# Hymba step on eight cores: order of the first loads, staging buffers, turns of the second stage, rows of the low queries, exponentials by bank

### Which function is being tuned?

```python
xn = rms_norm(h, norm_w[l])
rq, rf, ri, rg, aq, ak, av, ag = jnp.split(jnp.einsum('btd,de->bte', xn, w_in[l]), ...)
# HGRN2: forget gates from rf; S_t = diag(f_t) S_{t-1} + (1 - f_t) i_t^T, o_t = S_t^T q_t
o_rec, S_new = hgrn2_scan(rec_heads(rq), rec_heads(k_in), rec_heads(ri), rec_heads(log_f), S0)
y_rec = rms_norm(o_rec, hgrn_norm_w[l]) * jax.nn.silu(rg)
# differential attention over meta tokens, prompt, and (samples) 8192 cached rows found by page_table
s = jnp.einsum('bqhcd,bkhcd->bhcqk', qi, kf) * scale
p = jax.nn.softmax(jnp.where(mask, s, -jnp.inf), axis=-1)
a = p[:, :, 0] - lam * p[:, :, 1]
o_att = jnp.einsum('bhqk,bkhv->bqhv', a, vf)
y_att = rms_norm(o_att, subln_w[l]) * (1.0 - lam_init) * jax.nn.silu(ag)
out = jnp.einsum('bte,ed->btd', jnp.concatenate([y_rec, y_att], axis=-1), w_out[l])
return h + out, S_new, k_new, v_new          # followed by a final rms_norm
```

### What was edited?

- The three small loads (parameters, core constants, page table) are issued ahead of the own columns, and the first weights in one run; row indices of the page table are made first, so that the gathers start then. Staging buffers: eight instead of six.
- At the start all engines take the second weight before the first group's squares; TensorE runs an input round ahead of that group's norm.
- In the second stage the cache tiles are reduced in two portions, each after its half turn; the tiles of values per group become 5, 6, 6, 8, 7; the sample's softmax is spread over one turn. ScalarE takes five copies out of PSUM from VectorE.
- The low parts of the queries go to 128 rows, with zeros in the 64 rows of the other component.
- The meta keys stand behind the own keys, and each of the four banks of scores has one exponential. The difference is left unnormalized (p1 minus a factor times p2, one pass), and the norm's epsilon is scaled instead, through one more small matmul.

The diff, cut:

```diff
-V_STEPS = {("2", 2): 5, ("2", 3): 5, ("2", 4): 5, ("2", 5): 8, ("2", 6): 9}
+V_STEPS = {("2", 2): 5, ("2", 3): 6, ("2", 4): 6, ("2", 5): 8, ("2", 6): 7}
...
-STAGES = 6
+STAGES = 8
...
-    return [(P * n, P, n) for n in range(PRE // P)] + [(PRE + META + P * u, P, 15 + u) for u in range(t + 1)] + [(PRE, META, 14)]
+    return [(P * n, P, n) for n in range(PRE // P)] + [(PRE + P * u, P, 15 + u) for u in range(t + 1)] + [(PRE + P * (t + 1), META, 14)]
...
-QL = sb("QL", [P, H, NQ], F16)
+QL = sb("QL", [P, HC, NQ], F16)
...
-    part = (it[:, 0], it[:, 1], zt[:, 0:2], zt[:, 2:4])[b - 2]
+    part = (it[:, 0], it[:, 1], zt[:, 0:2], zt[:, 2:4], et, vt)[b - 2]
...
+    def d_turn():
         pe.wait_ge(d_mx, 1)
         pe.transpose(PS[0:HC, 7, 16:16 + P], dsm[:, 0:HC], ident).then_inc(d_tr, 1)
+
+    def d_spread():
         pe.wait_ge(d_dg, 1)
         pe.matmul(PS[:, 7, 160:160 + HC], ones[0:HC, :], dsm[0:HC, 16:16 + HC], start=True, stop=True).then_inc(d_bc, 1)
...
     own_forget_rounds()
+    round_("i", "own", 0)
     square_sums(1)
-    for t in range(3):
-        round_("i", "own", t)
-
     turn_meta()
+    round_("i", "own", 1)
+    round_("i", "own", 2)
+
     for g in range(NBLK):
...
-            d_softmax()
+            d_turn()
         if g < 5:
             level(2 * g)
+        if g == MAXIMUM_AT + 1:
+            d_spread()
         round_("K", g, 1)
-        if g == MAXIMUM_AT + 1:
-            d_sums()
         if g < 4:
             level(2 * g + 1)
         round_("V", g, 0)
+        if g == MAXIMUM_AT + 1:
+            d_sums()
         if g == 5:
...
-        rows = slice(64 * c, 64 * c + 64)
         qs = slice(1 + P * t, 1 + P * t + P)
         hh = 2 * h + c
 
         def block(out, first, w, start=True):
             pe.matmul(out, Q2[:, hh, qs], K2[:, hh, first:first + w], start=start, stop=False, skip_group_check=True)
-            return pe.matmul(out, QL[rows, h, qs], K2[rows, hh, first:first + w], start=False, stop=True, skip_group_check=True)
+            return pe.matmul(out, QL[:, hh, qs], K2[:, hh, first:first + w], start=False, stop=True, skip_group_check=True)
 
...
+            pe.wait_ge(ql_clear, 1)
...
-        pe.matmul(PS[:, 4, P:P + NQ], ones[:, :], ssum[:, 0:NQ], start=True, stop=True).then_inc(e_ss, 1)
+        pe.matmul(PS[:, 4, P:P + NQ], ones[:, :], qbc[:, 0:NQ], start=True, stop=False, skip_group_check=True)
+        pe.matmul(PS[:, 4, P:P + NQ], ones[:, :], epsd[:, h % 2, :], start=False, stop=True, skip_group_check=True).then_inc(e_ss, 1)
...
+        else:
+            act.wait_ge(w_lo, STAGES)
...
         act.activation(wT[0:r, m % 2, :], gate_z(m), ACT.Exp).then_inc(w_done, 1)
+
+    def keep_outputs(pair):
+
+        act.wait_ge(o_full, pair + 1)
+        act.activation(RQ[:, 2 * pair:2 * pair + 2, 1:], PS[:, 6, :].rearrange("p (u t) -> p u t", u=2), ACT.Copy).then_inc(o_ev, 1)
+
+    def keep_decayed():
+
+        for t in range(2):
+            act.wait_ge(kd_full, t + 1)
+            act.activation(Am[:, t * G:(t + 1) * G], PS[:, 4 + t, :], ACT.Copy).then_inc(kd_ev, 1)
+        act.wait_ge(os_ev, 1)
+        act.activation(RQ[:, :, 0:1], dsm[:, 48:52].unsqueeze(2), ACT.Copy).then_inc(o_ev, 1)
 
     def recurrence_scales(pair):
...
-
+    for q in range(WTILES):
+        weight(1, q)
+    squares(1)
+    scales(1)
+    gate_exp()
     act.wait_ge(lam_in, 1)
     act.activation(lamt[:, 2:4], lamt[:, 0:2], ACT.Exp)
     act.activation(lbt, lbt, ACT.Exp).then_inc(lam_e, 1)
-    squares(1)
-    weight(1, 0)
-    weight(1, 1)
-    scales(1)
-    weight(1, 2)
     high(1)
-    weight(1, 3)
-    gate_exp()
...
+            if g == 5:
+                keep_outputs(j)
+        if g == 5:
+            keep_decayed()
 
...
-        act.activation(dst[:, PRE:PRE + META], PS[:, 4, 0:META], ACT.Exp, bias=b, scale=0.125,
-                       accum_out=sums[:, c, 7:8]).then_inc(p_meta, 1)
-        for k in range(NBLK):
-            e = act.activation(dst[:, BLK * k:BLK * k + BLK], PS[:, k // 2, BLK * (k % 2):BLK * (k % 2) + BLK], ACT.Exp,
-                               bias=b, scale=0.125, accum_out=sums[:, c, k:k + 1])
-            if k % 2:
-                e.then_inc(p_bank, 1)
-        w = P * (t + 1)
-        act.activation(dst[:, PRE + META:PRE + META + w], PS[:, 3, BLK:BLK + w], ACT.Exp, bias=b, scale=0.125,
-                       accum_out=sums[:, c, 8:9]).then_inc(p_bank, 1)
+        act.activation(dst[:, PRE + w:PRE + w + META], PS[:, 4, 0:META], ACT.Exp, bias=b, scale=0.125,
+                       accum_out=sums[:, c, 4:5]).then_inc(p_meta, 1)
+        for k in range(4):
+            v = G if k < 3 else BLK + w
+            act.activation(dst[:, G * k:G * k + v], PS[:, k, 0:v], ACT.Exp, bias=b, scale=0.125,
+                           accum_out=sums[:, c, k:k + 1]).then_inc(p_bank, 1)
 
     def turned(s, part):
...
-            e = ve.tensor_tensor(QL[rows, :, :], QT[rows, :, :], Q2[rows, c::2, :], ALU.subtract)
+            e = ve.tensor_tensor(QL[rows, c::2, :], QT[rows, :, :], Q2[rows, c::2, :], ALU.subtract)
...
-
+    ve.tensor_scalar(pg[:, :], pg[:, :], float(PT2), core[:, C_ROW:C_ROW + 1], ALU.mult, ALU.add).then_inc(idx_made, 1)
...
     weight(0, 3)
+    for q in range(WTILES):
+        weight(1, q)
+    evict_own_z()
+    add_squares(1)
+    lam = par[:, PR_LAM:PR_END].rearrange("p (a d) -> p a d", a=4)
+    link(ve.tensor_tensor(lam[:, 0:3:2, :], lam[:, 0:3:2, :], lam[:, 1:4:2, :], ALU.mult))
+    link(ve.tensor_reduce(lamt[:, 0:2], lam[:, 0:3:2, :], X, ALU.add))
+    ve.tensor_tensor(lbt, par[:, PR_LB:PR_LB + H], par[:, PR_LB:PR_LB + H], ALU.subtract).then_inc(lam_in, 1)
+    keep_meta()
+    normed(1)
...
-    weight(1, 0)
-    weight(1, 1)
-    normed(1)
+    low(1)
+    own_forget()
     ve.wait_ge(cst_in, 16)
     ve.tensor_copy(identb[:, :], ident)
...
-    low(1)
-    evict_own_z()
-    weight(1, 3)
-    keep_meta()
-    own_forget()
     keep_bound()
...
+    def step(l):
+        if l <= LEVELS:
+            pick(l)
+            if l + 1 <= LEVELS:
+                products(l + 1)
+
     for g in range(NBLK):
-        for l in (2 * g, 2 * g + 1):
-            low_keys(g, l % 2)
-            if l <= LEVELS:
-                pick(l)
-                if l + 1 <= LEVELS:
-                    products(l + 1)
-        gathered(("2", g))
-        if g == MAXIMUM_AT:
-
-            ve.wait_ge(red, TILES)
-            ve.tensor_reduce(dsm[:, 0:HC], sc[:, :, :].rearrange("p t h -> p h t"), X, ALU.max).then_inc(d_mx, 1)
+        tiles = list(STEP_TILES["2", g])
+        softmax = g == MAXIMUM_AT + 1
+        low_keys(g, 0)
+        if softmax:
+
             ve.wait_ge(d_tr, 1)
             link(ve.tensor_reduce(dsm[0:HC, 8:9], PS[0:HC, 7, 16:16 + P], X, ALU.max))
...
             ve.tensor_tensor(sc[:, :, :], sc[:, :, :], dsm[:, 24:24 + HC].unsqueeze(1).to_broadcast([P, 2 * TILES + 1, HC]), ALU.subtract).then_inc(d_sub, 1)
+        elif len(tiles) > 1:
+            for j in tiles[:len(tiles) // 2]:
+                reduce_tile(j)
+        low_keys(g, 1)
+        if softmax:
             ve.wait_ge(d_exp, 1)
...
+        step(2 * g + 1)
+        if softmax:
             ve.wait_ge(d_sum, 1)
             w = dsm[:, 40:48]
...
-        if g == 5:
-            for pair in range(2):
-                ve.wait_ge(o_full, pair + 1)
-                ve.tensor_copy(RQ[:, 2 * pair:2 * pair + 2, 1:], PS[:, 6, :].rearrange("p (u t) -> p u t", u=2)).then_inc(o_ev, 1)
-            for t in range(2):
-                ve.wait_ge(kd_full, t + 1)
-                ve.wait_ge(o_full, 2)
-                ve.tensor_copy(Am[:, t * G:(t + 1) * G], PS[:, 4 + t, :]).then_inc(kd_ev, 1)
-            ve.tensor_copy(RQ[:, :, 0:1], dsm[:, 48:52].unsqueeze(2)).then_inc(o_ev, 1)
+        for j in (tiles if softmax else tiles[len(tiles) // 2:]):
+            reduce_tile(j)
+        if g == MAXIMUM_AT:
+
+            ve.wait_ge(red, TILES)
+            ve.tensor_reduce(dsm[:, 0:HC], sc[:, :, :].rearrange("p t h -> p h t"), X, ALU.max).then_inc(d_mx, 1)
         if g == 6:
             ve.wait_ge(sn, 1)
...
-            a3 = asm.rearrange("p (c b) -> p c b", c=2)
-            link(ve.tensor_tensor(a3, sums2[:, s % 2], core[:, C_BLOCK:C_BLOCK + 9].unsqueeze(1).to_broadcast([P, 2, 9]), ALU.mult))
+            a3 = asm[:, 0:10].rearrange("p (c b) -> p c b", c=2)
+            link(ve.tensor_tensor(a3, sums2[:, s % 2], bankw.unsqueeze(1).to_broadcast([P, 2, 5]), ALU.mult))
             link(ve.tensor_reduce(asl[:, 0:2], a3, X, ALU.add))
-            link(ve.reciprocal(arw[:, 0:2], asl[:, 0:2]))
-            link(ve.tensor_scalar_mul(arw[:, 1:2], arw[:, 1:2], nlam))
+            link(ve.reciprocal(arw[:, 1:2], asl[:, 1:2]))
+            link(ve.tensor_scalar(arw[:, 0:1], arw[:, 1:2], asl[:, 0:1], nlam, ALU.mult, ALU.mult))
         a, b = (0, SPLIT) if part == 0 else (SPLIT, PRE + META + P * (t + 1))
         p1, p2 = Pw[s % 3][:, a:b], Pw[s % 3][:, KEYS + a:KEYS + b]
```

(97 more changed lines are left out.)

### Where does the old version spend its time?

The page is one execution under the profiler, slowest core; times in us unless marked ns, Lnnn a source line. Parts: engine busy times, 40 slices in busy tenths (PEclk is TensorE's granted clock), DMA queues, the critical chain, the costliest instruction groups (busy, mean ns, idle before and its releaser), DMA issues.

```text
span 729.0 us, 9544 instructions; the slowest of 8 cores (723.3 to 729.0 us)
## 1 busy us (share of the span) xinstructions
PE 616.9 (85%) x3691; PEld 393.6 (54%) x3691; DVE 504.7 (69%) x873; ACT 300.9 (41%) x656; POOL 99.3 (14%) x78
## 2 busy tenths in 40 slices
PE   0649799899999899879789969999594799998895
PEld 0424365447475365454658647667462356664784
DVE  1781976993949985950987777877758478888532
ACT  3541356754546644550011101111031477978531
POOL 0100000210101110200411302223211012322000
PEclk9979999989999999999999979999796559999998
DMA  8653142644463543570415506255614201111101
GB/s 268 211 156 121 54 124 92 200 147 150 121 198 89 182 138 105 147 226 12 126 58 166 173 1 203 85 177 183 192 34 143 84 0 53 51 36 53 59 1 58
DMA packets 22079, 85.22 MB, mean 117 GB/s; under 512 B 2561, under 2 KB 4225, under 8 KB 19346
## 3 DMA queue, kind: packets, MB, share of 16 engines
q1 hardware_dynamic: 12818, 51.05, 22.8%
q0 software_dynamic: 9216, 33.56, 14.6%
HBM read 73.52 MB, written 11.09 MB: 116 GB/s over the span
## 4 chain that ended last, share of the span: by engine, by line
PE 52%; DVE 30%; ACT 8%; issue 6%; DMA 3%; SPq 1%; DVEq 0%; ACTq 0%
PE PS L415 32%; DVE xo_all L1375 4%; DVE ring L1361 3%; PE PS L766 3%; PE PS L794 3%; DVE W_all L1215 3%; PE PS L713 2%; PE PS L532 2%; PE PS L712 2%; DVE sc L1362 2%; PE PS L432 2%; ACT region L872 2%; ACT ring L1115 1%; DVE dsm L1616 1%; DMA pg<-pages 1%
## 5 line engine op out<-in xcount | busy, mean ns | idle before, releaser
L415 PE MATMUL PS<-W_all,xb 128*128 128x512 f16 x1008 | 229.2, 386 | 0.0
L415 PEld LDWEIGHTS PS<-W_all,xb 128*128 128x128 f16 x1008 | 100.4, 100 | 119.8 <-issue 8.7
L1709 POOL DMA_INDIRECT ring<-kcache,pg x32 | 39.6, 1237 | 347.3 <-DVE sc L1362 314.8
L415 PE MATMUL PS<-xb,W_all 128*128 128x256 f16 x672 | 77.0, 276 | 0.0
L415 PEld LDWEIGHTS PS<-xb,W_all 128*128 128x128 f16 x672 | 66.5, 99 | 9.4
L1375 DVE SCALAR_TENSOR_TENSOR xo_all<-ring,sc,xo_all 128x128 f32<-128x128 f32 x248 | 67.9, 346 | 5.3 <-DMA ring<-vcache,pg 2.1
L910 ACT ACTIVATE region<-PS 64x512 f16<-64x512 f32 (+1 forms) x36 | 19.7, 548 | 87.9 <-PE PS L415 87.7
L415 PE MATMUL PS<-xo_all,W_all 128*128 128x257 f16 (+1 forms) x480 | 55.7, 277 | 0.0
L1709 POOL DMA_INDIRECT ring<-vcache,pg x32 | 35.5, 1108 | 129.5 <-DVE xo_all L1375 84.7
L712 PE MATMUL PS<-region,Q 128*128 128x512 f16 (+3 forms) x104 | 35.5, 342 | 20.2 <-ACT xb L1112 11.3
L415 PEld LDWEIGHTS PS<-xo_all,W_all 128*128 128x128 f16 x480 | 47.2, 99 | 9.2 <-issue 1.3
(11 more groups left out here) (263 smaller groups left out, 925.5 us busy)
## 6 DMA issues: line engine op xcount, KB each, us to landing
wst<-wall SPq DMA_DIRECT2D x36, 512.0 KB, 4.9
region<-xg SPq DMA_DIRECT2D x7, 1024.0 KB, 7.2
x_halves_scratch<-xb SPq DMA_DIRECT2D x7, 1024.0 KB, 8.7
xb<-x_halves_scratch SPq DMA_DIRECT2D x7, 1024.0 KB, 9.7
region<-wall SPq DMA_DIRECT2D x4, 512.0 KB, 10.9
region<-xg_own SPq DMA_DIRECT2D x2, 546.0 KB, 4.2
gate_scratch<-region SPq DMA_DIRECT2D x2, 514.0 KB
region<-xg_own SPq DMA_DIRECT2D x1, 1028.0 KB, 7.6
```

The lines of the kernel that those rows point to most:

```text
L415: mm = pe.matmul(out, lhsT, rhs, start=(k == 0), stop=(k == 3 * DC - 1), skip_group_check=True)
L1709: pool.indirect_dma_start(out=tile_of(j), out_offset=None, in_=src, in_offset=bass.IndirectOffsetOnAxis(ap=pg[:, u:u + 1], axis=0)).then_i ...
```

### How fast was the old version?

| | |
|---|---|
| median of 3 runs | 731.48 us (728.74 to 792.37) |
| the profiled execution, time and span | 730.75 us, 729.0 us |
| spans of the 8 cores | 723.3 to 729.0 us |
| TensorE matmuls busy | 616.9 us (85%) |
| VectorE busy | 504.7 us (69%) |
| ScalarE busy | 300.9 us (41%) |
| chain that ended last, by engine | PE 52%, DVE 30%, ACT 8%, issue 6%, DMA 3% |
| a projection round of 24 matmuls, 512 columns, in the chain at 154.46 us | 5.18 us |

### Faster or slower?

Faster: a run takes 8.0% less time than it did.

The changed kernel takes 671.77 us (670.36 to 672.32, 4 runs) against 730.81 us of the kernel before; the ratio is 0.9198, 95% interval 0.917 to 0.9226. Some executions of every kernel here, as the one of 792.37 us before, are slower on the cores of one die or of both, and only the others are compared, run with run, or core with core on the other die.

What follows compares the result with a forecast made beforehand. Each stage was taken as bound differently: page table at the start, VectorE's value tiles in the second stage, the score turn's chain in attention. 9 + 12 + 17 = 38 us, from 731.5 to 693 us, range 675 to 712.

Steps and rivals of the forecast that it cites:

- The second stage: 500 to 570 us: splitting value tiles and moving five evictions to ScalarE wins 12 of TensorE's 21.7 us idle.
- The start: Start of the kernel: small loads first and eight staging buffers win 4 + 8 us, less 3 for page gathers.
- The 4 us for the earlier sums: Start: with small loads first, the squares already there are summed some 4 us sooner.
- The gap of 11.3 us: Start, TensorE from 40.6 to 51.9 us: with eight staging buffers most of it goes, counted as 8 us.
- 3 us were taken off for page gathers: Start: gathers now start early and share the DMA engines with the weights, a loss of 3 us.
- Attention: Attention stage: 1.1 us off each 7.1 us score turn, 16 turns, 17 us.
- the exponentials: Attention turn: whole-bank exponentials drop one fixed cost, some 0.2 us, for each of two banks.
- the queue ahead of them: Attention turn: whole-bank exponentials also drop the queue in front of them; no separate size given.
- the dropped pass of VectorE: Attention: one VectorE pass per half step goes too; no separate size given within 1.1 us a turn.
- That 64 rows leave the weight load exposed, and full rows hide it: Attention scores: 512-column matmuls cost 0.32 us against a projection's 0.216; full rows should save 0.2 us a bank.
- The tail: End of the kernel, after attention: hardly changes.
- The way to the other side: Gathers cancel the start's gain, finer turns hold up banks, attention saves 0.3 us a turn: near 735 us; no separate chance.

### Why was the prediction wrong in size, though right in direction?

The kernel was forecast at 693 us, between 675 and 712, and takes 671.8. The main cause of the gain is that TensorE waits far less for VectorE's order of work in the second stage: this stage got 28.3 us shorter of 60.4, and the part behind the last level went from 91 to 69 us with TensorE's idle time from 17.7 to 1.5 us. Over the whole stage TensorE's idle time fell by 19.9 us, and its matmul time for the same work by 8.1 us, at a granted clock that rose from 0.94 to 0.98 in the first part and from 0.88 to 1.00 in the second. The start gave 16.4 us, attention 15.9.

- **The second stage was mis-sized, 12 us forecast and 28.3 measured.** This is the step that failed most. The forecast looked at one window, 500 to 570 us, whose last 6 us are attention already, and took 12 of TensorE's 21.7 idle us there; it put the waits ahead of the window, and the clock, at nothing. Three causes lay in the stage. (1) Five copies out of PSUM stood behind eight value tiles on VectorE, and TensorE waited 8.4 us for the first; given to ScalarE alone, they made the kernel before 11.9 us faster (719.7 us). The gain is more than the wait: the own outputs had also run at half clock after it, 4.2 us in place of 2.2, and the last tiles had begun 10 us late. (2) Nine value tiles at the end, in one piece behind the last low keys, outlasted TensorE; the changed kernel with the tiles in one piece and the old counts took 681.9 us, 10.1 us more, and TensorE waited 12.7 us for the first exponentials of attention. (3) The sample's softmax, a chain of hand-overs between three engines from 411.5 to 423 us on VectorE, held up the low keys and then a level, for which TensorE waited 7.1 us from 421.3 on, outside the window that the forecast looked at; in one piece again it cost 6.1 us, and TensorE's waits for levels went from 5.4 to 10.1 us, as before the change. The three add up to 28.1 us, close to the 28.3; but the first was measured on the kernel before and the other two on the changed one, so the close fit does not show that they never overlap.
- **The start was mis-sized, 9 us forecast and 16.4 measured.** The 4 us for the earlier sums were right (first projections at 22.7 in place of 27.6, 4.8 us). The gap of 11.3 us ahead of the next round vanished whole and not by 8 us. Before, the chain in that gap is the norm of the first group, small constants and the splits of the second weight, without a load landing in it; now the splits and one input round stand ahead of the norm. What the order and what the two more staging buffers are worth by themselves, no run separates. And 3 us were taken off for page gathers that now share the DMA engines with the weights. That happens, but costs far less: with the gathers issued late again the first projections started at 22.6 us in the mean of the eight cores, against 23.1, with 1.9 us as the largest difference, since the squares and the norm of the own columns are ready hardly sooner. The start alone on the kernel before gave 713.6 us, ratio 0.9765, and its lead of 16.6 us at the second stage was whole at the end.
- **Attention came out as forecast, 17 us against 15.9, with the parts wrong, so the close sum is partly luck.** The forecast put the exponentials first, with 0.2 us for each of two banks of a turn, 6.4 us over 16 turns, and more for the queue ahead of them. Taken back one at a time from the changed kernel, the low queries over 128 rows are worth 9.1 us (680.9 us with 64 rows), the dropped pass of VectorE 8.4 and 10.7 us (680.18 and 682.47 us; 107 us of attention become 115 with it), and whole-bank exponentials only 1.2 and 3.6 us (672.98 and 675.33 us with two a bank). The shares overlap, so they add up to more than the whole.
- **That 64 rows leave the weight load exposed, and full rows hide it, was right.** A score matmul of 512 columns went from 0.32 to about 0.22 us at full clock and from 0.54 to 0.43 at half clock, and both matmuls of a pair did, though only one of them had 64 rows. The load itself takes the same on 64 rows and on 128 (means of 94 and 98 ns in attention before). The Trainium skill, page "TensorE: Matmul & The Clock Gate", section "LDWEIGHTS (loading the stationary operand)", says that its time follows the columns and not the rows, 128 / 1.2 = 107 ns by its formula, an estimate; the trace agrees in that the two means are nearly the same, and both lie somewhat under it. The Trainium skill says on that page too, section "Step-by-step: what each phase is for", that a weight load is pulled ahead of a running matmul when row groups don't conflict or it goes to the background buffer. Here the loads of 128 rows in a row were hidden, and those in a stream that alternates between 128 and 64 rows were not: 0.10 us of each matmul's 0.32 us at full clock is the load.
- **The tail did not change**, as forecast: 42.5 us from the first output matmuls in the chain before, 42.7 after.

The way to the other side did not come about: the early gathers took 0.5 us of the start and not all of it, and finer turns held no bank up, since TensorE was busy for 67.5 of the 69 us of the last turns. Its time of some 735 us also had no sum behind it: with 0.3 us a turn saved in attention, held-up banks would have had to cost 8 us, and no row gave that.

### What carries over to other kernels?

Where an engine runs a fixed order, look for short hand-overs (a copy out of PSUM, a small reduction) that stand behind long work for which nobody waits: move them to an idle engine or cut the long work in portions. A wait that is removed can give back more than its own length, here 11.9 us for 8.4, when later long work on the partner engine starts sooner and the clock stays up. To size such a change, sum the waits over the whole stage by what they wait for, not over one window; and try to keep all matmuls of a stream on the same rows, if need be with zeros, which gave 9.1 us here. Where cores differ, read them all: at the start of the changed kernel one core of eight has a chain without the landing of the first weight, and that core alone would say that the early gathers cost nothing.

### What was not expected?

- A pair of matmuls on 128 and on 64 rows loses the hidden weight load of both, 0.10 us each: 9.1 us over 16 turns.
- The second quarter of the first weight took 11.7 us to land after the change (3.53 to 15.24), in the chain of the slowest core, with the DMA engines 0.90 busy in the first 23 us; with the gathers late the first projections of that core still started only 0.2 us sooner.
- TensorE's granted clock over the whole span rose along with the loss of the gaps, from 0.917 to 0.960 on the slowest core, and matmul time fell from 616.9 to 589.4 us, though the changed kernel has 8 matmuls more. No single step gives it all: 0.923 with the start alone, 0.928 with the five copies alone, 0.950 with everything but the full rows.
- One more VectorE pass of 0.75 us a half step, 11 to 12 us in all, costs 8 us in attention, where VectorE was busy for only 86 of 107 us: its idle time could not take the whole pass.
